# Feed-forward: the down projections of two parts as seven products of half blocks

## What was changed

The down projections of the first two parts of each layer are done as seven products as well: two output blocks at a time, 8 hidden blocks, the token halves and the halves of the hidden blocks as the two-by-two grid. Each such down pair takes a place in the order of pairs (FF_ORDER), and its weights go through the same sums. For the inputs, two hidden rows at a time (one even, one odd block) are mixed by VectorE, rounded to their high parts by ScalarE, and their low parts are subtracted by GpSimd. The first up pair of the next part stands ahead of the four down pairs of a part. The gated rows of these parts are left without their norm factor, which multiplies the down sums instead.

```diff
+MIXED_PARTS = 2
+def ff_order():
+    order, starts = [], [sum(FF_PARTS[:part]) for part in range(len(FF_PARTS))]
+    for part, n in enumerate(FF_PARTS):
+        order += [("up", part, k) for k in range(1 if part else 0, n)]
+        if part < MIXED_PARTS:
+            order += [("up", part + 1, 0)] + [("down", part, m) for m in range(KC // 2)]
+    return order, starts
+FF_ORDER, FF_STARTS = ff_order()
+FF_PAIRS = len(FF_ORDER)
+FF_MIXES = sum(FF_PARTS[:MIXED_PARTS]) // 2
...
+        hidden_mix = (xa_mix, xb_mix)
+        def hid_single(m):
+            at = 3 * 4 * TH if m == 0 else 4 * TH + (m - 1) * 2 * TH
+            return (hid_bottom if m == 0 else hid_top)[:, at:at + 2 * TH].rearrange("p (h t) -> p h t", h=2)
+        def hid_double(m):
+            at = m * 4 * TH if m < 3 else 0
+            return (hid_bottom if m < 3 else hid_top)[:, at:at + 4 * TH].rearrange("p (b h t) -> p b h t", b=2, h=2)
+        def hid_mix(layer, m, h):
+            return hidden_mix[layer][:, :, m, h, :].rearrange("p (a b) t -> p a b t", a=2)
+        hid_rows = hbuf[:, 0:4:2, :].rearrange("p a (b t) -> p a b t", b=2)
...
+            def hidden_mix_low(layer, part, m):
+                pool.wait_ge(hid_mix_high, mixes_before(layer, part) + m + 1)
+                TT(hid_mix(layer, m, 1), hid_rows, hid_mix(layer, m, 0).bitcast(F32), ALU.subtract).then_inc(hid_mix_low, 1)
...
+                for n in range(2, FF_PAIRS):
+                    pair_low(up + n // 2, f0 + n, n % 2)
+                    kind, part, k = FF_ORDER[n - 2]
+                    if kind == "up" and part < MIXED_PARTS and k % 2 == 1:
+                        hidden_mix_low(layer, part, k // 2)
+                lows(down, down + KC // SLOTS)
...
+                def hidden_mix_high(part, m):
+                    act.wait_ge(hid_mixed, mixes_before(layer, part) + m + 1)
+                    nc.scalar.copy(hid_mix(layer, m, 0), hid_rows).then_inc(hid_mix_high, 1)
...
+                    copied(f, 4, GATE_ROW[s][:, TH:], UP_ROW[s])
+                    if more:
+                        last_sum_high(f + 1, s1)
+                    if n == 0:
+                        rms_finish(norm, bank=NORM_BANK)
+                        first_copy(f + 1, I1, s1)
+                    if kind == "down" and k == KC // 2 - 1:
+                        act.wait_ge(tile_done[2 * (1 - s) + 1], up + (n - 1) // 2 + 2)
+                        hidden_high(f0 + FF_ORDER.index(("up", part + 1, 0)), part + 1, 0)
+                    if kind == "up" and part < MIXED_PARTS and k % 2 == 1:
+                        hidden_mix_high(part, k // 2)
...
-                    own.done(TT(UP_ROWS[s], UP_ROWS[s], halves(rstd[:]), ALU.mult))
-                    dve.wait_ge(silu_ready, f + 1)
-                    TT(UP_ROWS[s], UP_ROWS[s], halves(sq[:, s, :]), ALU.mult).then_inc(ff_ready, 1)
-                def hidden_low(f, k, s):
-                    dve.wait_ge(ff_hi, f + 1)
-                    TT(halves(hidden_lo[:, k, :]), UP_ROWS[s], halves(hidden_hi[:, k, :]).bitcast(F32), ALU.subtract).then_inc(ff_lo, 1)
-                    if s == 1:
-                        for j in (2, 3):
-                            dve.sem_inc(evicted[j], 1)
...
+                    if part >= MIXED_PARTS:
+                        own.done(TT(UP_ROWS[s], UP_ROWS[s], halves(rstd[:]), ALU.mult))
+                    dve.wait_ge(silu_ready, hidden_at(layer, part, k) + 1)
+                    mixes = mixes_before(layer, min(part, MIXED_PARTS)) + (k // 2 if part < MIXED_PARTS else 0)
+                    if k % 2 == 0 and mixes > 0:
+                        dve.wait_ge(hid_mix_low, mixes)
+                    TT(halves(hbuf[:, 2 * s, :]), UP_ROWS[s], halves(sq[:, s, :]), ALU.mult).then_inc(rows_free, 1)
+                    rows_taken(s)
+                def down_added(n, m):
+                    I, s = up + n // 2, n % 2
+                    dve.wait_ge(tile_done[2 * s + 1], I + 2)
+                    summed = own.mark(TT(UP_ROWS[s], UP_ROWS[s], halves(hbuf[:, 2 * s + 1, :]), ALU.add))
+                    first = own.mark(TT(sq[:, s, :], GATE_ROW[s], rstd[:], ALU.mult))
+                    dve.sem_inc(evicted[s], 1)
+                    own.wait(summed)
+                    second = own.mark(TT(UP_ROWS[s], UP_ROWS[s], halves(rstd[:]), ALU.mult))
+                    own.wait(first)
+                    TT(res[:, 2 * m, :], sq[:, s, :], res[:, 2 * m, :], ALU.add)
+                    own.wait(second)
+                    TT(halves(res[:, 2 * m + 1, :]), UP_ROWS[s], halves(res[:, 2 * m + 1, :]), ALU.add).then_inc(rows_free, 1)
+                    rows_taken(s)
+                made = {}
+                def hidden_low(part, k):
+                    even, odd = hbuf[:, 0, :], hbuf[:, 2, :]
+                    row, m = (even, odd)[k % 2], k // 2
+                    dve.wait_ge(hid_high, hidden_at(layer, part, k) + 1)
+                    if part >= MIXED_PARTS:
+                        TT(hidden_lo[:, k, :], row, hidden_hi[:, k, :].bitcast(F32), ALU.subtract).then_inc(hid_low, 1)
+                    elif k % 2 == 0:
+                        one = hid_single(m)
+                        TT(one[:, 1, :], row[:, 0:TH], one[:, 0, :].bitcast(F32), ALU.subtract).then_inc(hid_low, 1)
+                        dve.wait_ge(hid_low, hidden_at(layer, part, k) + 1)
+                        made["t1"] = own.mark(TT(even[:, 0:TH], even[:, TH:], even[:, 0:TH], ALU.subtract))
+                    else:
+                        two = hid_double(m)
+                        own.wait(made["t1"])
+                        own.mark(TT(even[:, TH:], odd[:, TH:], even[:, TH:], ALU.subtract))
+                        TT(two[:, :, 1, :], halves(row), two[:, :, 0, :].bitcast(F32), ALU.subtract).then_inc(hid_low, 1)
+                        dve.wait_ge(hid_low, hidden_at(layer, part, k) + 1)
+                        own.done(TT(odd[:, TH:], odd[:, TH:], even[:, 0:TH], ALU.subtract))
+                        TT(odd[:, 0:TH], odd[:, 0:TH], odd[:, TH:], ALU.subtract).then_inc(hid_mixed, 1)
...
+                    if kind == "up":
+                        gate_and_up(n - 1, part, k)
+                    if kind == "down":
+                        down_added(n - 1, k)
...
+            def hidden_inputs(layer):
+                mix = hidden_mix[layer]
+                return {"w11": lambda k, h: hid_single(k)[:, h, :], "w12": lambda k, h: hid_double(k)[:, 0, h, :],
+                        "sum4": lambda k, h: hid_double(k)[:, 1, h, :], "sum1": lambda k, h: mix[:, 0, k, h, :],
+                        "diff": lambda k, h: mix[:, 1, k, h, :], "w22": lambda k, h: mix[:, 2, k, h, :],
+                        "sum2": lambda k, h: mix[:, 3, k, h, :]}
...
-                for part, n, f0, up, down in ff_parts(layer_n):
-                    first = 0
-                    if part == 0:
-                        up_pair(f0, up, 0, x_mix, lead=layer_n)
-                        pe.wait_ge(evicted[1], up + 1)
-                        sum_running(norm, bank=NORM_BANK, last_square=SQUARES[KC - 1])
-                        up_pair(f0 + 1, up, 1, x_mix)
-                        first = 1
-                    with pe.Fori(first, n // 2) as i:
+                f0, up, down = layer_n * FF_PAIRS, START[f"up{layer_n}"], START[f"down{layer_n}"]
+                x, own_x = normed_inputs(x_mix), hidden_inputs(layer_n)
+                def quads(first, last):
+                    with pe.Fori(first, last) as i:
                         for s in range(2):
-                            up_pair(i * 2 + (f0 + s), i + up, s, x_mix)
-                    ready_k = lambda k: pe.wait_ge(ff_lo, f0 + k + 3)
-                    if part < len(FF_PARTS) - 1:
-                        with pe.Fori(0, KC // SLOTS) as i:
-                            for j in range(SLOTS):
-                                dense(i + down, j, hidden, n, ready_k if j == 0 else None)
-                    else:
-                        for k0, k1 in ((0, n - 1), (n - 1, n)):
-                            for j in range(2):
-                                dense(down, j, hidden, n, ready_k if j == 0 else None, part=(k0, k1))
-                        for c in range(2, KC - layer_n):
-                            dense(down + c // SLOTS, c % SLOTS, hidden, n)
+                            seven_products(i * 2 + (f0 + s), i + up, s, x)
+                seven_products(f0, up, 0, x, lead=layer_n)
+                pe.wait_ge(evicted[1], up + 1)
+                sum_running(norm, bank=NORM_BANK, last_square=SQUARES[KC - 1])
+                seven_products(f0 + 1, up, 1, x)
+                at = 1
+                for part in range(MIXED_PARTS):
+                    lead_down, last_down = (FF_ORDER.index(("down", part, m)) for m in (0, KC // 2 - 1))
+                    quads(at, lead_down // 2)
+                    for n in range(lead_down // 2 * 2, last_down // 2 * 2 + 2):
+                        if n == lead_down:
```

(206 more changed lines are left out.)

31 lines of the change are left out of this document (17 added, 14 removed).

## The computation

```python
def swiglu_ffn(x, w_up, w_down):
    gate, up = jnp.split(x @ w_up, 2, axis=-1)
    return (jax.nn.silu(gate) * up) @ w_down

def second_block(x, ...):          # 512 tokens, 1024 features, d_ff = 2816 (22 blocks of 128)
    h = x                          # x comes from first_block (gated recurrences and retention)
    for l in range(2):
        ...                        # l = 0: a conformer convolution; l = 1: banded attention
        h = h + swiglu_ffn(rmsnorm(h, norm_ffn[l]), ffn_w_up[l], ffn_w_down[l])
    return rmsnorm(h, norm_final)
```

## Where the time went without the edit

| | before |
|---|---|
| time, median of 3 | 1587.54 us |
| profiled execution, span | 1588.5 us |
| TensorE busy | 1557.8 us (98%) |
| VectorE busy | 1050.6 us (66%) |
| ScalarE busy | 816.2 us (51%) |
| GpSimd busy | 812.8 us (51%) |
| chain that ended last | TensorE 79%, VectorE 3%, ScalarE 2%, GpSimd 2% |
| granted TensorE clock in tenths | 8 in the first of 40 slices, 9 (90% or more) in all others |

### One profiled run, no edit

The page is one execution under the profiler, slowest core; times in us unless marked ns, Lnnn a source line. Parts: engine busy times, 40 slices in busy tenths (PEclk is TensorE's granted clock), DMA queues, the critical chain, the costliest instruction groups (busy, mean ns, idle before and its releaser), DMA issues.

```text
span 1588.5 us, 26988 instructions
## 1 busy us (share of the span) xinstructions
PE 1557.8 (98%) x10227; PEld 1356.5 (85%) x10227; DVE 1050.6 (66%) x1622; ACT 816.2 (51%) x1334; POOL 812.8 (51%) x459
## 2 busy tenths in 40 slices
PE   6999999999999999999999999999999999999997
PEld 4888888888887878478998998988788998998996
DVE  6887587597597859977734643664666762572555
ACT  4555455355356535376633542654666652453453
POOL 1444345345345439827655654654116665564653
PEclk8999999999999999999999999999999999999999
DMA  9322322322323365712332332352112333233231
GB/s 376 140 93 80 120 83 91 119 82 90 119 81 102 128 116 153 187 53 81 107 119 80 106 119 81 105 182 96 54 41 68 106 112 100 93 106 115 85 117 69
DMA packets 53640, 172.86 MB, mean 109 GB/s; under 512 B 5403, under 2 KB 11580, under 8 KB 53052
## 3 DMA queue, kind: packets, MB, share of 16 engines
q1 hardware_dynamic: 47296, 159.90, 30.6%
q10 hardware_dynamic: 6268, 11.95, 3.2%
HBM read 165.48 MB, written 6.36 MB: 108 GB/s over the span
## 4 chain that ended last, share of the span: by engine, by line
PE 79%; DVE 3%; issue 2%; ACT 2%; POOL 2%; DVEq 0%; ACTq 0%; POOLq 0%
PE gps L2026 13%; PE gps L2028 12%; PE gps L2027 12%; PE gps L2449 6%; PE gps L2451 6%; PE gps L2450 6%; PE aps L2449 3%; PE aps L2451 3%; PE aps L2450 3%; PE gps L2386 2%; PE gps L2084 1%; PE gps L2086 1%; PE gps L2085 1%; POOL w_lo L619 1%; PE aps L2527 1%
## 5 line engine op out<-in xcount | busy, mean ns | idle before, releaser
L619 POOL TENSOR_TENSOR w_lo<-w_raw,w_hi 128x1024 fp32r<-128x1024 f32 x172 | 437.4, 2547 | 545.9 <-ACT w_hi L741 545.8
L2026 PE MATMUL gps<-xa_hi,w_hi 128*128 128x512 f32 x767 | 306.6, 400 | 2.6 <-DVE xa_lo L1380 2.6
L2027 PE MATMUL gps<-xa_lo,w_hi 128*128 128x512 f32 x767 | 299.9, 391 | 0.0
L2028 PE MATMUL gps<-xa_hi,w_lo 128*128 128x512 f32 x767 | 299.8, 391 | 0.0
L741 ACT CAST w_hi<-w_raw 128x1024 fp32r<-128x1024 f32 x172 | 180.0, 1046 | 155.6 <-PE gps L2028 75.2
L2026 PEld LDWEIGHTS gps<-xa_hi,w_hi 128*128 128x128 f32 x767 | 144.6, 188 | 35.3 <-DVE xa_lo L1380 4.1
L2028 PEld LDWEIGHTS gps<-xa_hi,w_lo 128*128 128x128 f32 x767 | 144.6, 188 | 31.1
L2027 PEld LDWEIGHTS gps<-xa_lo,w_hi 128*128 128x128 f32 x767 | 144.8, 189 | 27.6
L2026 PE MATMUL gps<-xb_hi,w_hi 128*128 128x512 f32 x378 | 148.2, 392 | 0.0
L2028 PE MATMUL gps<-xb_hi,w_lo 128*128 128x512 f32 x378 | 147.2, 389 | 0.0
L2027 PE MATMUL gps<-xb_lo,w_hi 128*128 128x512 f32 x378 | 147.1, 389 | 0.0
(11 more groups left out here) (428 smaller groups left out, 4324.9 us busy)
## 6 DMA issues: line engine op xcount, KB each, us to landing
w_raw<-weights_dram SPq DMA_DIRECT2D x268, 512.0 KB, 3.5
ada_w<-ada_in_dram SPq DMA_DIRECT2D x8, 1024.0 KB, 18.1
gates<-ret_tab_dram ACTq DMA_DIRECT2D x4, 1024.0 KB, 6.0
spread<-glu_scratch_dram SPq DMA_DIRECT2D x12, 270.0 KB, 5.1
rel_scratch_dram<-rel_rows ACTq DMA_DIRECT2D x1, 3072.0 KB, 34.5
x<-x_turned_dram SPq DMA_DIRECT2D x2, 1024.0 KB, 7.2
res<-xT_dram ACTq DMA_DIRECT2D x1, 2048.0 KB, 9.5
bias<-rel_scratch_dram ACTq DMA_DIRECT2D x1, 2048.0 KB, 9.8
```

Of the source, the lines that this page charges most:

```text
L619: TT(w_lo[:, j, :], w_raw[:, j, :], w_hi[:, j, :].bitcast(F32), ALU.subtract).then_inc(lo_ready[j], 1)
L2026: mm(gps[:, j, :], w_hi[:, j, w], x[0][:, k, :], start=k == 0, stop=False)
L2027: mm(gps[:, j, :], w_hi[:, j, w], x[1][:, k, :], start=False, stop=False)
L2028: last = mm(gps[:, j, :], w_lo[:, j, w], x[0][:, k, :], start=False, stop=k == blocks - 1)
```

## Measured

About level: a run takes 0.25% more time than it did.

The changed kernel takes 1593.48 us, the median of 19 runs (1589.0 to 1596.63), against 1589.06 us for the kernel before (1587.21 to 1591.13, 19 runs): a ratio of 1.0025, 95% interval 1.0018 to 1.0032. It is 4.4 us slower, and the prediction was 1582.7 us, faster.

The account below looks back on a forecast made before the run. TensorE was taken to set the time where the change acts: 12.8 us of its work removed, less about 8 us of four waits, leaves 4.8 us, 1587.5 - 4.8 = 1582.7 us, 8 times in 10 between 1577.5 and 1588.5.

Parts of the forecast that it names:

- seven half-block products save 12.8 us in 16 pairs: Feed-forward, first two parts of both layers: each two down blocks take 10.08 in place of 10.88 us, 16 times.
- each part waits some 2 us for its last mix: Start of the down pairs: mix ready some 2 us after TensorE wants it, four times, about 8 us.
- the wait costs its own length and no more: Start of the down pairs: four waits of some 2 us were priced at about 8 us in all.
- VectorE's mixes fit into its idle time: Feed-forward pairs: VectorE's new mixes and the sums of the down weights fit into its idle time within a pair.
- 12.8 less 8 leaves 4.8 us: Whole kernel: 12.8 us removed from TensorE, less about 8 us of waits, gives 1587.5 - 4.8 = 1582.7 us.
- its way to be slower: Four down-pair starts: GpSimd and ScalarE fall behind by 3 us more each, waits 20 us; slower by over 0.3%: 0.07.
- its price for this case, 1594.7 us: Whole kernel, if the waits at the four down-pair starts make 20 us: the time is 1594.7 us.

## Review

### Why the prediction was wrong

The forecast was 1582.7 us, 4.8 us under the 1587.54 us known then for the kernel before; the change took 1593.48 against 1589.06 us. Main cause: at the start of the down pairs, four times in all, TensorE stands still for 2.05 us until GpSimd has the low part of the last mix (the last two hidden rows of a part, mixed as input of the down pairs), and its granted clock then often falls for some 16 matmuls, another 1.5 us. With only that wait moved 30 matmuls later, the kernel took 1580.92 us, 12.6 us less and 0.5% under the kernel before.

- *That seven half-block products save 12.8 us in 16 pairs was right.* A down pair takes 10.08 us where two down blocks took 10.88. With that wait moved, and with the late VectorE steps named below moved too, the two feed-forward stages were 11.1 us shorter than before.
- *That each part waits some 2 us for its last mix was right, and to the size:* 2.05 us, four times, 8.2 us, for 8 forecast. The chain was as told: ScalarE's last sum, its 1.06 us cast, GpSimd's subtraction of 2.75 us (2.55 forecast).
- *That the wait costs its own length and no more was wrong.* Behind the first of the four waits the granted clock was 0.63 over 2.9 us, and 16 matmuls started every 0.21 us in place of 0.12: 1.5 us a time, 6.0 us in the profiled execution. With 17 idle matmuls put into the wait, and the wait left, the clock stayed at 1.00, the stages became 5.7 us shorter and the kernel took 1590.39 us, 3.1 us less. The Trainium skill, TensorE: Matmul & The Clock Gate, section on the HAM clock gate, says that the gate sets the clock by how busy TensorE has lately been; this trace agrees, with 0.61 to 0.66 after 2.05 us of standstill and 1.00 where the wait was filled.
- *That VectorE's mixes fit into its idle time was wrong where a part begins.* Behind the down pairs two small steps on the first gated row stand ahead of the gate product. One of them takes 1.40 us there and the same size takes 0.42 us where GpSimd is idle, so the gate product (the gate sums times the norm factor) comes 2.1 us late and TensorE waits 1.38 us for a copy that hangs on it: with two smaller waits 2.3 us a layer, 4.6 us in all. With these steps, and ScalarE's cast ahead of them, moved half a pair ahead, the wait of 1.38 us shrank to 0.56, 2.6 of the 4.6 us came back in the stages, and the kernel took 1590.7 us, 2.8 us less. The reason that the steps are slow is read from the trace, not from a run that takes GpSimd's work away: 16 of 16 instances of that step began during a GpSimd instruction and ended 0.27 to 0.29 us after it.
- The step of the sum that failed is the last, "12.8 less 8 leaves 4.8 us": it priced a wait at its own length and the new steps on VectorE at nothing, so two terms were missing, up to 6.0 us for the clock and 4.6 us for the late gate products. 8.2 + 6.0 + 4.6 - 12.8 = 6.0 us, and the stages grew by 5.9 us in the profiled execution. The median grew by 4.4 us; the clock's fall does not come behind every wait (two of four in another execution), which makes the term smaller on average. How often it came in the timed runs can only be estimated: the profiled execution with four falls had a mean granted clock of 0.990 and the kernel before 0.995, the 19 runs had 0.992 in the middle, so two to three falls, some 3.6 us in place of 6.0, and a sum of 3.6 us for the 4.4 measured.
- The forecast named contention between GpSimd and VectorE as its way to be slower, but at the wrong place: it was to lengthen the four waits, which stayed at 2.05 us, and lay on the gate product of the next part instead. That its price for this case, 1594.7 us, is near the measured 1593.48 is luck.

### What to carry to other kernels

Price a wait of TensorE by what comes behind it as well: here 2.05 us of standstill cost up to 3.6 us. Where a dependency comes late at a change of stage, put the wait at the product that reads it and run first what needs nothing of it; moving that one wait turned a loss of 0.25% into a gain of 0.5%. When small VectorE steps on rows in SBUF are added beside a busy GpSimd, take their duration from rows that begin during a GpSimd instruction, and keep them from standing ahead of what TensorE waits for.

### What the runs showed of the hardware that was not expected

- A 128x256 VectorE subtraction with both inputs and its output in SBUF took 0.42 us in 16 of 16 instances of a line that ran while GpSimd was idle, and 1.40 to 1.49 us in 16 of 16 of another that began during a GpSimd instruction; these ended 0.27 to 0.29 us after GpSimd's instruction. Of a third line of this size, 12 instances that began just ahead of a GpSimd instruction took 0.42 or 0.43 us, and 4 that began during one took 1.40. A 128x512 addition to the residual with both inputs in SBUF also began during a GpSimd instruction, took 1.77 us and ended 0.55 us after it, 16 of 16 times; the gate product of the same size, with one input in PSUM, took 0.68 or 0.69 us in all 42 instances that began during one. GpSimd's own 128x512 instructions beside the slow subtractions took 1.29 to 1.50 us. The Trainium skill, SBUF — State Buffer, section "Who interferes with whom", says that a VectorE instruction with two SBUF inputs contends with a GpSimd instruction that reads SBUF; the trace agrees. The two lines, with ns of the shortest, the median and the longest:

```profile
L1992 DVE TENSOR_TENSOR hbuf<-hbuf x16: 1395/1438/1489, 749.9 to 1440.8; 128x256 f32<-128x256 f32 x16
...
L1996 DVE TENSOR_TENSOR hbuf<-hbuf x16: 416/418/420, 758.1 to 1449.7; 128x256 f32<-128x256 f32 x16
```

- The same standstill of 2.05 us was followed by a granted clock of 0.61 to 0.66 over 2.9 us in four of four places of one execution, and of 0.58 and 0.69 in two of four of another, with 1.00 in the other two. The two standstills of 1.38 us in the first of these executions were followed by a clock of 1.00.
